# Scaled k and b of a chunked RWKV-7 recurrence kept dense, with their products per head in diagonal quadrants and the chunks written out

**Profiler page.** The page is one execution under the profiler, slowest core; times in us unless marked ns, Lnnn a source line. Parts: engine busy times, 40 slices in busy tenths (PEclk is TensorE's granted clock), DMA queues, the critical chain, the costliest instruction groups (busy, mean ns, idle before and its releaser), DMA issues. The chain is left out here.

```text
span 2325.1 us, 50221 instructions
## 1 busy us (share of the span) xinstructions
PE 2084.6 (90%) x21386; PEld 1868.9 (80%) x21386; DVE 954.6 (41%) x1541; ACT 650.8 (28%) x1071; POOL 110.4 (5%) x159
## 2 busy tenths in 40 slices
PE   4689889998899999994999859999998989999995
PEld 4556557776899999993899559998974889999995
DVE  5323442222443333338631665455224353333334
ACT  2212334442332212214432423233101132212222
POOL 0001000340000000000000000000122000000000
PEclk7788799999999999996999569999967899999997
DMA  3023300873223223211221000001021123232321
GB/s 120 4 64 94 106 0 26 250 243 104 73 73 94 78 84 89 71 56 51 71 74 46 9 2 1 0 0 36 2 71 37 46 64 90 77 105 73 95 68 40
DMA packets 228930, 156.22 MB, mean 67 GB/s; under 512 B 12488, under 2 KB 221231, under 8 KB 228672
## 3 DMA queue, kind: packets, MB, share of 16 engines
q1 hardware_dynamic: 223156, 135.94, 19.7%
q0 software_dynamic: 5376, 18.36, 2.6%
q10 hardware_dynamic: 268, 0.08, 0.0%
HBM read 148.97 MB, written 5.34 MB: 66 GB/s over the span
## 5 line engine op out<-in xcount | busy, mean ns | idle before, releaser
L311 PE MATMUL ps<-ffn_xh,ffn_wh 128*128 128x280 f32 x1408 | 298.4, 294 | 18.0 <-DVE ffn_xl L1351 13.7
L311 PE MATMUL ps<-ffn_xh,ffn_wl 128*128 128x280 f32 x1408 | 299.6, 294 | 0.0
L311 PE MATMUL ps<-ffn_xl,ffn_wh 128*128 128x280 f32 x1408 | 296.9, 292 | 0.0
L311 PEld LDWEIGHTS ps<-ffn_xh,ffn_wh 128*128 128x128 f32 x1408 | 226.6, 190 | 19.0 <-issue 18.8
L311 PEld LDWEIGHTS ps<-ffn_xh,ffn_wl 128*128 128x128 f32 x1408 | 226.9, 191 | 0.0
L311 PEld LDWEIGHTS ps<-ffn_xl,ffn_wh 128*128 128x128 f32 x1408 | 224.5, 190 | 0.0
L1253 ACT CAST ffn_wh<-wa 128x1024 fp32r<-128x1024 f32 x88 | 91.3, 1041 | 208.1 <-PE ps L311 180.5
L311 PE MATMUL ps<-ffn_hid_h,ffn_wl 128*128 128x280 f32 x704 | 148.2, 292 | 0.0
L311 PE MATMUL ps<-ffn_hid_l,ffn_wh 128*128 128x280 f32 x704 | 147.6, 291 | 0.0
L311 PE MATMUL ps<-ffn_hid_h,ffn_wh 128*128 128x280 f32 x704 | 147.6, 291 | 0.0
L317 DVE TENSOR_TENSOR ffn_wl<-wa,ffn_wh 128x1024 fp32r<-128x1024 f32 x88 | 107.6, 1225 | 86.7 <-ACT ffn_wh L1253 86.7
(11 more groups left out here) (352 smaller groups left out, 3818.8 us busy)
## 6 DMA issues: line engine op xcount, KB each, us to landing
wa<-in_ffn_w_gate SPq DMA_DIRECT2D x44, 512.0 KB, 3.7
wa<-in_ffn_w_up SPq DMA_DIRECT2D x44, 512.0 KB, 3.7
arena<-in_cache SPq DMA_DIRECT2D x77, 160.0 KB, 3.5
wb<-in_ffn_w_down SPq DMA_DIRECT2D x16, 768.0 KB, 4.4
wb<-in_ffn_w_down SPq DMA_DIRECT2D x16, 640.0 KB, 4.1
arena<-in_cache POOLq DMA_DIRECT2D x63, 160.0 KB, 3.6
wb<-in_cache SPq DMA_DIRECT2D x40, 160.0 KB, 3.3
wb<-in_cache POOLq DMA_DIRECT2D x28, 160.0 KB, 3.6
```

What stands on the lines that cost most here:

```text
L311: mm = nc.tensor.matmul(dst[:, s, 0:HALF], a[:, c * width:(c + 1) * width], b[:, c, s * HALF:(s + 1) * HALF], start=first and n == 0, stop ...
```

**Old kernel.**

| what | value |
|---|---|
| median of 3 runs | 2322.74 us (2318.93 to 2323.47) |
| profiled execution, its own time | 2326.76 us |
| its span in the trace | 2325.1 us |
| TensorE matmul busy | 2084.6 us (90%), 21386 instructions |
| VectorE busy | 954.6 us (41%) |
| ScalarE busy | 650.8 us (28%) |
| window 1460 to 1500 us, within the loop of chunks: TensorE, VectorE, ScalarE busy | 38.40, 18.33, 11.95 us of 40 |
| granted TensorE clock in that window | 1.00 of full speed |

**Task.**

```
def step(S, inp):
    r_t, w_t, k_t, v_t, kk_t, a_t = inp
    sa = jnp.einsum('bhij,bhj->bhi', S, -kk_t)
    S = S * w_t[:, :, None, :] + sa[..., None] * (kk_t * a_t)[:, :, None, :] + v_t[..., None] * k_t[:, :, None, :]
    return S, jnp.einsum('bhij,bhj->bhi', S, r_t)
```

**Patch.**

`scale` writes the scaled k and b densely (`kd`, `bd`, 64 columns a pair of heads) with one instruction each; `bn`, the clears of `bnd` and `knd`, and `both` go away. The turns of k and b and the products `ab` and `ak` are done per head, 64 rows and 64 columns of the array each, head 0 in the upper left quadrant and head 1 in the lower right one, as the other products of the chunk were already. The hardware loops over the chunks become Python loops, so their instructions are written out eight times.

```diff
-        bnd, knd = room(NP * 2 * L), room(NP * 2 * L)
+        bd, kd = room(NP * L), room(NP * L)
...
-        lw, cum, winv, fresh, vc, bn = (room(NP * L) for _ in range(6))
+        lw, cum, winv, fresh, vc = (room(NP * L) for _ in range(5))
...
-        v_own = [room(DB * L, DB), room(DB * L, DB), by_run(flat(mid)), by_run(flat(far))]
-        v_own += [by_run(flat(x)[:, n * DB * L:(n + 1) * DB * L]) for x in (knd, bnd) for n in range(2)]
+        v_own = [room(DB * L, DB) for _ in range(4)] + [by_run(flat(x)) for x in (mid, far, kd, bd)]
...
-        def both(name, g, lhs, rhs):
-
-            for c in range(4):
-                mm = nc.tensor.matmul(ps[:, BANKS[name][g], c * 2 * L:(c + 1) * 2 * L], lhs[:, 4 * g + c], rhs[:, 4 * g + c],
-                                      start=True, stop=True)
-            return mm
...
-            for b, src in ((0, knd), (7, bnd), (6, vc)):
+            for b, src in ((0, kd), (7, bd), (6, vc)):
                 if src is vc:
                     pe.wait_ge(moved, (i + 1) * 2)
                     waited(pe)
                 for c in range(NP):
-                    if src is not vc:
-                        mm = nc.tensor.matmul(ps[:, b, c * L:(c + 1) * L], src[:, c], eye, start=True, stop=True)
-                        continue
                     for h in range(2):
                         rows = slice(RH * h, RH * h + RH)
                         mm = nc.tensor.matmul(ps[rows, b, c * L:(c + 1) * L], src[rows, c], eye[rows], start=True, stop=True)
...
             for g in range(2):
-                both("ab", g, bnd, ar).then_inc(made["ab"], 1)
-            for g in range(2):
-                heads("nab", g, L, [(lo(ar), lo(bn))]).then_inc(made["nab"], 1)
-            for g in range(2):
-                both("ak", g, knd, ar).then_inc(made["ak"], 1)
+                heads("ab", g, 2 * L, [(lo(bd), whole(ar))]).then_inc(made["ab"], 1)
+            for g in range(2):
+                heads("nab", g, L, [(lo(ar), lo(bd))]).then_inc(made["nab"], 1)
+            for g in range(2):
+                heads("ak", g, 2 * L, [(lo(kd), whole(ar))]).then_inc(made["ak"], 1)
...
         def scale(dve, j, n):
             at = bass.ds(j * L, n)
             if n < L:
-                for x in (bnd, knd):
+                for x in (bd, kd):
                     nc.vector.memset(x, 0.0).then_inc(fresh_s, 1)
                 dve.wait_ge(fresh_s, 3)
             dve.wait_ge(grown, j * 2 + 2)
-            for dst, src in ((bnd, bv), (knd, k)):
-                for h in range(2):
-                    rows = slice(RH * h, RH * h + RH)
-                    op = nc.vector.tensor_tensor(dst[rows, :, L * h:L * h + n], src[rows, :, at], winv[rows, :, 0:n], ALU.mult)
-            op.then_inc(bk_scaled, 1)
-
-            if n < L:
-                nc.vector.memset(bn, 0.0).then_inc(fresh_s, 1)
-                dve.wait_ge(fresh_s, 4)
-            nc.vector.tensor_tensor(bn[:, :, 0:n], bv[:, :, at], winv[:, :, 0:n], ALU.mult).then_inc(bk_scaled, 1)
+            for dst, src in ((bd, bv), (kd, k)):
+                nc.vector.tensor_tensor(dst[:, :, 0:n], src[:, :, at], winv[:, :, 0:n], ALU.mult).then_inc(bk_scaled, 1)
...
-                with pe.Fori(0, NCH) as i:
+                for i in range(NCH):
                     chunk_tensor(pe, i)
                 last_tensor(pe)
...
-                with act.Fori(0, NCH) as i:
+                for i in range(NCH):
                     chunk_scalar(act, i, L, True)
...
-                with pool.Fori(0, NCH - 1) as i:
+                for i in range(NCH - 1):
                     move(pool, i + 1, L)
...
-                nc.vector.memset(bnd, 0.0).then_inc(opened0, 1)
-                nc.vector.memset(knd, 0.0).then_inc(opened0, 1)
...
-                with dve.Fori(0, NCH - 1) as i:
+                for i in range(NCH - 1):
                     chunk_vector(dve, i, L, L)
```

More of the change, by code:

```diff
@@ L1720, in heads @@
             return mm
-        def both(name, g, lhs, rhs):
-            for c in range(4):
-                mm = nc.tensor.matmul(ps[:, BANKS[name][g], c * 2 * L:(c + 1) * 2 * L], lhs[:, 4 * g + c], rhs[:, 4 * g + c],
-                                      start=True, stop=True)
-            return mm
-        lo, hi = lambda x: (x, 0, L), lambda x: (x, L, 2 * L)
+        lo, hi, whole = lambda x: (x, 0, L), lambda x: (x, L, 2 * L), lambda x: (x, 0, 2 * L)
         def chunk_tensor(pe, i):
@@ L1981, in chunk_vector @@
                 nc.vector.memset(ar, 0.0).then_inc(fresh_s, 1)
-                dve.wait_ge(fresh_s, 5)
+                dve.wait_ge(fresh_s, 4)
             dve.wait_ge(grown, i * 2 + 1)
@@ L2132, in _ @@
                 nc.vector.memset(st, 0.0).then_inc(opened0, 1)
-                nc.vector.memset(bnd, 0.0).then_inc(opened0, 1)
-                nc.vector.memset(knd, 0.0).then_inc(opened0, 1)
                 nc.vector.memset(wc[:, :, 0:1], 1.0).then_inc(opened0, 1)
-                dve.wait_ge(opened0, 5)
+                dve.wait_ge(opened0, 3)
                 nc.vector.memset(fresh[:, :, 0:1], 0.0).then_inc(opened0, 1)
-                dve.wait_ge(opened0, 6)
+                dve.wait_ge(opened0, 4)
                 decay(dve, 0, L)
                 scale(dve, 0, L)
-                with dve.Fori(0, NCH - 1) as i:
+                for i in range(NCH - 1):
                     chunk_vector(dve, i, L, L)
```

**Estimate beforehand.** The prediction took TensorE to bound the recurrence, as long as VectorE keeps up. Its terms, 14 + 2.5 + 5 + 5 + 4 + 1 = 31.5 us off 2322.7, gave 2291 us, range 2280 to 2306.

**Effect.** The kernel now needs 1.1% less time.

| | changed kernel | kernel before |
|---|---|---|
| first comparison, median | 2295.82 us (2290.1 to 2310.97) | 2323.1 us |
| repeated beside the experiments, median | 2291.81 us (2284.67 to 2312.41) | 2318.41 us (2313.92 to 2336.37) |
| ratio, first | 0.9892 (0.9851 to 0.9934) | 1 |
| ratio, repeated | 0.9889 (0.9853 to 0.9925) | 1 |

The change saves 27 us, 1.1%. Two executions of the changed kernel were profiled. The second stands for the median, so the stages are read from it.

What follows compares the result with a forecast made beforehand.

Steps and rivals of the forecast that it cites:

- the term for the loops: In the chunk loops: ending the hardware loops gives perhaps 0.1 us a chunk, 1 us in the sum.
- Turns of k and b: In nine chunks on TensorE: full-array groups of 3.71 us become about 2.16, saving 1.55 us a chunk, 14 us.
- Products `ab` and `ak`: In the chunks on TensorE: quadrant pairs save 0.3 us a chunk, 2.5 us, as VectorE's masking is nearly as long.
- Scaling on VectorE: Shorter VectorE scaling cuts TensorE's waits: 5 us in seven chunks, 5 in the eighth; with clears gone, 4 before the first matmul.
- The rival: In the written-out chunks: instruction fetching starves TensorE, 15% on eight chunks, 41 us, ending about 2332 us; chance of slower 0.04.

**Why the prediction was right in its total and wrong in one step.**

The forecast was 2291 us (2280 to 2306), 31.5 us less than before, as the sum of six terms. Measured were 2295.82 us and, repeated, 2291.81 us against 2318.41, a gain of 27 us. The main cause of the gain is cheaper TensorE work in every chunk: a chunk with no wait for instructions takes 30.3 us instead of 33.5. It is had only because the loops were written out in the same change: the changed kernel with its hardware loops put back took 2327.88 us, ratio 1.0024 (0.9998 to 1.0049) to the kernel before, so all of the gain was gone.

That the total came out is in part luck. What TensorE gained was forecast too low by some 9 us (the turns of k and b 17 us for 14 in nine chunks, the products 5 for 2.5, a shorter turn of v 1 and the clock in the first chunk 2 that were not counted), the term for the loops too high by some 13. And the forecast's own reasoning, without its 1 us for the loops, would have put the changed kernel with its loops kept at about 2292 us, where it measured 36 us more.

- **Turns of k and b, forecast 1.55 us saved a chunk.** Right, and a little low. They take 1.86 us instead of 3.71 (sixteen 128-row matmuls became 32 of 64 rows, two at a time): 1.85 us a chunk, about 15 us in the eight chunks and 17 in nine. The Trainium skill ("TensorE: Matmul & The Clock Gate", "Part 3: Packing small matmuls — row/col tiling") says that each tile of the array can hold its own weights and work on its own output slice, so that matmuls in different tiles run at the same time; the trace agrees, with two quadrant matmuls in half the time of one full one.
- **Products `ab` and `ak`, forecast 0.3 us saved a chunk.** Mis-sized: with `nab` they take 4.4 us instead of 5.04, 0.6 us saved, and TensorE had no new wait for VectorE's masking.
- **Scaling on VectorE, forecast 5 us over seven chunks and 5 in the eighth, 4 ahead of the first matmul.** The mechanism held: TensorE's waits for the adds behind the scaling, 7.1 us in all, disappeared, 3 us of them in the eighth chunk, and the stretch ahead of the first matmul shrank from 10.2 to 5.8 us. The half-speed stretch behind the eighth chunk's wait went too: that chunk had taken 4.2 us more than the chunks before it, of which 2.3 is its longer wait, so about 2 us are the clock, as forecast. A gain that the forecast did not have came in the first chunk: the clock was still low at its start, for 9.6 us before and 4.5 us after the change, and it took 5.4 us less, against 3.2 us in a chunk at full clock. With the quadrant products in loops in both kernels, the dense scaling alone took the median from 2339.94 to 2327.88 us, 12 us for the 14 of the forecast, though up to the last chunk their two traces differ by only 3.2 us.
- **"Ending the loops gives perhaps 0.1 us a chunk, 1 us."** This is the step that failed, twice over. First, it was a loss. With the chunks written out TensorE waits 9.6 us in the eight chunks with nothing to wait for but its instructions, against 0.9 us in the loops before, and behind the longest of these waits, 2.85 us, it runs at half clock for some 6 us (granted 0.50). The six chunks in the middle took 194 us, where six without such waits would take 182: 12 us are lost there. Without that loss the six would have saved 19 us; less the 12, and with the 5.4 us of the first chunk and the 7.1 of the eighth, the eight chunks save the 19.1 us of the trace. Second, the forecast treated the loops as a side matter, while they decide the sign. The change makes the body of the loop longer, from 416 matmuls (1,664 weight loads and matmuls in the trace) to 448 (1,792). At that length TensorE stops for about 4 us at each of the seven turns of the loop, and runs at half clock for some us after it. That it is the length was shown from both sides: with the loops put back and the body cut to 416 matmuls, two of the three terms of the output product left out, the waits for issue fell from 37.3 to 0.8 us; with the kernel before and its body grown to 448 matmuls, all of the old kinds (v turned over three times), they rose from 0.9 to 30.1 us.
- **The rival, that TensorE starves for instructions when the chunks are written out, with 41 us and a time of 2332 us.** The mechanism is real and its size was under a third: 9.6 us of waits, some 12 us with the half clock behind them. In the kernel before, written out alone, the waits were 3.6 us and the kernel 0.2% slower (1.0022, 1.0002 to 1.0043). The forecast judged it from the last chunk, which had always been written out and ran at the loop's pace; one chunk is too short to show waits that come about once in a chunk, and the longest ones stand at a load of 2 MB that falls into the seventh.

The Trainium skill ("Runtime: NRT & Kernel Launch", section "Instruction fetch mechanics") states that TensorE has a 128 KiB instruction memory, 2,048 instructions, filled in blocks of 16 KiB, and that a taken branch to a block outside the current window of two costs a fetch before anything runs. The traces agree that such a fetch costs a standstill: with 1,664 weight loads and matmuls in the body the instruction queue moved 0.10 MB over some 230 us of looping, with 1,792 it moved 0.90 MB, and the waits stand at the head of the loop. They do not agree with a window of two blocks. By the page's figures a body of 1,664 is an estimated 6.5 blocks, and it looped without a fetch at its turns; here the measurement decides. Where between the two lengths the edge lies, and how many waits and increments of semaphores fill the body besides, was not measured. The same section calls the cost of crossing a block mostly hidden; in this straight-line code, with a matmul record every 29 ns, the waits for instructions came to 9.6 us in 260.

**What to carry to other kernels.**

A hardware loop has a length up to which its instructions stay at hand, and a tuned kernel may sit just below it: a change that adds instructions to the body has to be costed at the turn of the loop too (here 4 us a turn and half clock behind it), and where it goes over, writing the loop out is part of the change and not an ornament. Writing out is not free either: the dense chunks in a loop short enough to stay at hand would take an estimated 15 us less up to the last chunk than written out (249 against 263.7 us, worked out from the run with two of the three terms of the output product left out), so a shorter body is worth looking for first. Before crediting a change made of two parts, run each part alone; here no part alone was faster than the kernel before (1.0099 for the quadrants within loops, 1.0024 for the quadrants and the short scaling within loops, 1.0022 for writing out), and only both together were (0.9889). Small float32 products whose operands lie in two halves of the array are cheaper as two quadrant products than as one block-diagonal product, in TensorE time (1.86 against 3.71 us) and in the work of laying the blocks out (1.29 us against 2.78 and a fifth operation).

**What the runs showed of the hardware.**

- A turn of a loop whose body is too long costs TensorE 3.5 to 4.6 us of standing still, and the clock with it. With the changed kernel's loops put back the granted clock was 0.57 in the 4 us behind one such wait, mostly its lower level of 1.2 GHz, and 1.00 in the windows on both sides. With the old kernel's body grown, the full-array turns behind the wait ran at a granted clock of 0.50 and took 7.06 us instead of 3.79.
- The same program, at the same products, fell to half clock near 1629 us in one execution and near 1654 us in another; TensorE had been busy for 4.8 us or more of every 5 from 1615 us on in the first, and without a gap since 1627 us in the second. The first lost 17 us in the last chunk by it (106.3 against 89.0 us). Executions of the changed kernel range from 2284.67 to 2312.41 us, those of the kernel before from 2313.92 to 2336.37, and a spell of this kind is large enough for that spread; that it is the cause of all of it is not shown.
- Straight-line TensorE code of quadrant matmuls waits for instructions in about one place a chunk, mostly for 0.2 to 1.6 us (0.84 MB of instructions in 230 us). The longest waits stand at the start and end of a 2 MB load that keeps the DMA engines busy at some 400 GB/s: 1.64 and 2.85 us in one execution, 1.92 and 2.59 in the other, 1.93 at its end with the old kernel written out, 2.14 at its end with the changed kernel's loops put back. In the loop that stays at hand the same load brought no such wait.
